# Last two feed-forward slices chunk by chunk, one down product over both, and the last output pieces on three engines

## The diff under test

In slices 0 to 5 the order stays, with four buffers for the squared relu instead of two. Slices 6 and 7 are done chunk by chunk: both up products of a chunk, then one down product that sums over both slices (8 sums of 8 products), added to `x1T` once. The norm of a chunk stands after the up products of the next one. VectorE scales the pieces of chunks 0 and 1 right after the chunk's additions, those of chunk 2 between the additions of chunk 3. There are eight output buffers, one for each channel block. Of the last chunk, VectorE scales pieces 0 to 4; for pieces 5 to 7 GpSimd multiplies by the norm, ScalarE by the gain, and ScalarE's queue stores them. The loads of the up and down weights of a slice are issued at different points. The new semaphores are left out of the diff.

```diff
@@ -153,7 +153,9 @@
         if groups[k][7]:
             ylast[k] = len(ylast)
     fin4_order = [(1, 0), (0, 4), (0, 0), (1, 1), (0, 5), (0, 1), (1, 2), (0, 6), (0, 2), (1, 3), (0, 7), (0, 3)]
-    NF = 32
+
+    ups = [(e8, I) for e8 in range(6) for I in range(4)] + [(e8, I) for I in range(4) for e8 in (6, 7)]
+    NF = 24
 
     st = contextlib.ExitStack()
     with st:
@@ -252,9 +254,9 @@
         fup = [at("fup%d" % i, 4096, BF16, OFF_C1 + (8 + 8 * i) * KB) for i in range(2)]
         fdn = [at("fdn0", 4096, BF16, OFF_W), at("fdn1", 4096, BF16, OFF_C1 + 24 * KB)]
         xres = [at("xres%d" % i, 512, F32, OFF_YN + 2 * KB * i) for i in range(7)]
-        aT = [at("aT%d" % i, 4 * 512, BF16, OFF_HP + 4 * KB * i) for i in range(2)]
-        rl = [at("rl%d" % i, 4 * 512, F32, OFF_HP + 8 * KB + 8 * KB * i) for i in range(2)]
-        ostg = [at("ostg%d" % i, 512, F32, OFF_HP + 24 * KB + 2 * KB * i) for i in range(4)]
+        aT = [at("aT%d" % i, 4 * 512, BF16, OFF_HP + 4 * KB * i) for i in range(4)]
+        rl = [at("rl%d" % i, 4 * 512, F32, OFF_HP + 16 * KB + 8 * KB * i) for i in range(2)]
+        ostg = [at("ostg%d" % i, 512, F32, OFF_YN + 2 * KB * i if i < 7 else OFF_B + 4 * KB) for i in range(8)]
         rs2 = at("rs2", 512, F32, OFF_B)
         tv2 = at("tv2", 512, F32, OFF_B + 2 * KB)
         pss = nc.alloc_psum_tensor("pss", [128, 8 * 512], F32)
@@ -584,6 +586,8 @@
                 w.wait_ge(a_ln2, m)
                 if m == 0:
                     w.wait_ge(v_m1, 64)
+                elif m >= 4:
+                    w.wait_ge(v_dn, 8 * (21 + m))
                 for kc in range(8):
                     w.wait_ge(a_sq2, 8 * m + kc + 1)
                     ins = e.matmul(ps(7), onesb[:], sq2[:, kc * 512:(kc + 1) * 512], start=kc == 0, stop=kc == 7)
@@ -608,7 +612,7 @@
                         norm2(I - 1)
 
             def ffn_up(n):
-                e8, I = divmod(n, 4)
+                e8, I = ups[n]
                 w.wait_ge(d_fup[e8 % 2], 16 * (e8 // 2 + 1))
                 for fc in range(4):
                     if n >= 1:
@@ -621,35 +625,45 @@
                                        start=kc == 0, stop=kc == 7)
                     ins.then_inc(p_up, 1)
 
-            def ffn_down(n, norm_of=None):
-                e8, I = divmod(n, 4)
-                w.wait_ge(d_fdn[e8 % 2], 16 * (e8 // 2 + 1))
+            def ffn_down(d):
+                parts = [d] if d < NF else [NF + 2 * (d - NF), NF + 2 * (d - NF) + 1]
                 for dc in range(8):
-                    m = 8 * n + dc
+                    m = 8 * d + dc
                     if m >= 4:
                         w.wait_ge(v_dn, m - 3)
                     elif m == 3:
                         w.wait_ge(a_ln2, 4)
-                    if dc == 3 and norm_of is not None:
-                        w.wait_ge(a_ln2, 5 + norm_of)
-                    for fc in range(4):
-                        w.wait_ge(g_a, 4 * n + fc + 1)
-                        ins = e.matmul(ps(4 + dc % 4), fdn[e8 % 2][:, fc * 1024 + dc * 128:fc * 1024 + (dc + 1) * 128], aT[n % 2][:, fc * 512:(fc + 1) * 512],
-                                       start=fc == 0, stop=fc == 3)
+                    if dc == 3 and d > NF:
+                        w.wait_ge(a_ln2, 4 + d - NF)
+                    for n in parts:
+                        e8 = ups[n][0]
+                        w.wait_ge(d_fdn[e8 % 2], 16 * (e8 // 2 + 1))
+                        for fc in range(4):
+                            w.wait_ge(g_a, 4 * n + fc + 1)
+                            ins = e.matmul(ps(4 + dc % 4), fdn[e8 % 2][:, fc * 1024 + dc * 128:fc * 1024 + (dc + 1) * 128], aT[n % 4][:, fc * 512:(fc + 1) * 512],
+                                           start=fc == 0 and n == parts[0], stop=fc == 3 and n == parts[-1])
                     ins.then_inc(p_dn, 1)
-                    if dc == 0 and norm_of is not None:
-                        w.wait_ge(v_dn, m)
-                        norm2(4 + norm_of)
 
             ffn_up(0)
             norm2(3)
-            for n in range(NF):
-                if n + 1 < NF:
-                    ffn_up(n + 1)
-                ffn_down(n, n - 29 if n >= 29 else None)
-            w.wait_ge(v_dn, 256)
+            for d in range(NF):
+                ffn_up(d + 1)
+                ffn_down(d)
+            ffn_up(25)
+            ffn_up(26)
+            ffn_down(24)
+            ffn_up(27)
+            ffn_up(28)
+            norm2(4)
+            ffn_down(25)
+            ffn_up(29)
+            ffn_up(30)
+            norm2(5)
+            ffn_down(26)
+            ffn_up(31)
+            norm2(6)
+            ffn_down(27)
             norm2(7)
-
 
         @block.scalar
         def _(e):
@@ -760,7 +774,7 @@
                     if m < 4:
                         w.wait_ge(v_x1, 8 * m + kc + 1)
                     else:
-                        w.wait_ge(v_dn, 8 * (24 + m) + kc + 1)
+                        w.wait_ge(v_dn, 8 * (20 + m) + kc + 1)
                     w.wait_ge(p_nrm2, m)
                     e.activation(out=sq2[:, kc * 512:(kc + 1) * 512], in_=xsl(kc, m % 4), func=AF.Square, scale=1.0 / 32.0).then_inc(a_sq2, 1)
 
@@ -785,14 +799,21 @@
                 squares2(I)
             relus(0)
             rstd2(3)
-            for n in range(NF):
-                if n + 1 < NF:
-                    relus(n + 1)
-                if n >= 29:
-                    rstd2(n - 25)
-                if n >= 28:
-                    squares2(n - 24)
+            for n in range(1, 27):
+                relus(n)
+            squares2(4)
+            for I in range(1, 4):
+                relus(25 + 2 * I)
+                if I < 3:
+                    relus(26 + 2 * I)
+                rstd2(3 + I)
+                squares2(4 + I)
             rstd2(7)
+            for kc in range(5, 8):
+                w.wait_ge(g_o, kc - 4)
+                e.activation(out=ostg[kc][:], in_=ostg[kc][:], func=AF.Identity, scale=gf(kc)).then_inc(a_o, 1)
+                w.wait_ge(a_o, kc - 4)
+                e.dma_start(out=out_d[3, :, kc * 512:(kc + 1) * 512], in_=ostg[kc][:]).then_inc(d_out[kc], 16)
 
         @block.vector
         def _(e):
@@ -985,11 +1006,10 @@
                                        op0=ALU.mult, op1=ALU.mult).then_inc(v_h2, 1)
 
             def out_piece(I, kc):
-                n = 8 * I + kc
                 w.wait_ge(a_rs2, I + 5)
-                w.wait_ge(v_dn, 8 * (28 + I) + kc + 1)
-                w.wait_ge(d_out[n % 4], 16 * (n // 4))
-                e.scalar_tensor_tensor(out=ostg[n % 4][:], in0=xsl(kc, I), scalar=gf(kc), in1=rs2[:], op0=ALU.mult, op1=ALU.mult).then_inc(v_o, 1)
+                w.wait_ge(v_dn, 8 * (24 + I) + kc + 1)
+                w.wait_ge(d_out[kc], 16 * I)
+                e.scalar_tensor_tensor(out=ostg[kc][:], in0=xsl(kc, I), scalar=gf(kc), in1=rs2[:], op0=ALU.mult, op1=ALU.mult).then_inc(v_o, 1)
 
             for I in range(4):
                 for dc in range(8):
@@ -1004,18 +1024,20 @@
                         h2_piece(I - 1, 2 * dc - 7)
             for kc in range(8):
                 h2_piece(3, kc)
-            for n in range(NF):
-                I = n % 4
+            for d in range(28):
+                I = d % 4
                 for dc in range(8):
-                    m = 8 * n + dc
+                    m = 8 * d + dc
                     w.wait_ge(p_dn, m + 1)
                     w.wait_ge(v_dn, m - 31)
                     e.tensor_tensor(xsl(dc, I), ps(4 + dc % 4), xsl(dc, I), ALU.add).then_inc(v_dn, 1)
-                    if n >= 29 and dc >= 1:
-                        out_piece(n - 29, dc - 1)
-                if n >= 29:
-                    out_piece(n - 29, 7)
-            for kc in range(8):
+                    if d == 27 and dc >= 1:
+                        out_piece(2, dc - 1)
+                if d == 24 or d == 25:
+                    for kc in range(8):
+                        out_piece(d - 24, kc)
+            out_piece(2, 7)
+            for kc in range(5):
                 out_piece(3, kc)
 
         @block.gpsimd
@@ -1100,30 +1122,41 @@
                     load(Wb[6][:], wmrg_d[6], d_Wb[6])
                     load(Wb[7][:], wmrg_d[7], d_Wb[7])
 
-            def ffn_load(e8):
+            def up_load(e8):
                 load(fup[e8 % 2][:], wup_d[e8], d_fup[e8 % 2])
+
+            def down_load(e8):
                 load(fdn[e8 % 2][:], wdn_d[e8], d_fdn[e8 % 2])
 
             def squared(n):
                 for fc in range(4):
                     r = rl[n % 2][:, fc * 512:(fc + 1) * 512]
                     w.wait_ge(a_rl, 4 * n + fc + 1)
-                    w.wait_ge(p_dn, 8 * (n - 1))
-                    e.tensor_tensor(aT[n % 2][:, fc * 512:(fc + 1) * 512], r, r, ALU.mult).then_inc(g_a, 1)
+                    w.wait_ge(p_dn, 8 * (n - 3) if n < 28 else 8 * (25 + (n - 28) // 2))
```

(41 more changed lines are left out.)

## The computation

```
def rmsnorm(x, g):
    xf = x.astype(jnp.float32)
    y = xf * lax.rsqrt(jnp.mean(xf * xf, axis=-1, keepdims=True) + EPS)
    return (y * g.astype(jnp.float32)).astype(x.dtype)
...
        h2 = rmsnorm(x, norm2_g[l])
        x = x + jnp.square(jax.nn.relu(h2 @ w_up[l])) @ w_down[l]
    return rmsnorm(x, normf_g)
```

## The kernel as it stood

| | before |
|---|---|
| time, median of 3 runs | 1229.0 us (1225.64 to 1243.13) |
| the profiled execution's own time | 1226.93 us |
| its span (core 4, the slowest) | 1225.2 us |
| spans of the 8 cores | 1219.7 to 1225.2 us |
| PE (TensorE) busy | 1146.8 us, 94% |
| VectorE busy | 494.8 us, 40% |
| ScalarE busy | 559.2 us, 46% |
| GpSimd busy | 235.2 us, 19% |
| PE, VectorE, granted clock, from 1120 to 1160 us | 40.00 of 40 us, 15.51 us, 1.00 |
| the same, from 1195 to 1210 us | 9.62 of 15 us, 12.08 us, 0.89 |
| the same, from 1210 to 1226 us | 2.96 of 16 us, 6.75 us, 0.52 |

### Profiler output for the unedited kernel

The page is one execution under the profiler, slowest core; times in us unless marked ns, Lnnn a source line. Parts: engine busy times, 40 slices in busy tenths (PEclk is TensorE's granted clock), DMA queues, the critical chain, the costliest instruction groups (busy, mean ns, idle before and its releaser), DMA issues.

```text
span 1225.2 us, 22675 instructions; the slowest of 8 cores (1219.7 to 1225.2 us)
## 1 busy us (share of the span) xinstructions
PE 1146.8 (94%) x8356; PEld 593.7 (48%) x8356; DVE 494.8 (40%) x784; ACT 559.2 (46%) x733; POOL 235.2 (19%) x237
## 2 busy tenths in 40 slices
PE   5787878999999999999999999999999999999994
PEld 2334434666666666554444444444444444444441
DVE  2345675333333332224222265544333443344456
ACT  3577534788888888883222243111111111111342
POOL 3101023200000000005222102332333233332220
PEclk8788879999999999999999999999999999999997
DMA  9953001201001004009200374021404040321025
GB/s 213 244 155 104 1 1 26 45 2 32 2 2 32 2 2 78 2 3 176 56 1 1 57 202 95 1 40 29 69 1 69 1 69 5 66 37 33 1 96 179
DMA packets 19514, 68.39 MB, mean 56 GB/s; under 512 B 3136, under 2 KB 3296, under 8 KB 14688
## 3 DMA queue, kind: packets, MB, share of 16 engines
q0 software_dynamic: 6592, 31.54, 15.5%
q1 hardware_dynamic: 12528, 35.36, 9.4%
q10 hardware_dynamic: 288, 0.03, 0.0%
HBM read 89.34 MB, written 8.98 MB: 80 GB/s over the span
## 4 chain that ended last, share of the span: by engine, by line
PE 87%; DMA 4%; DVE 3%; ACT 3%; issue 2%; POOL 0%; DVEq 0%; ACTq 0%; SPq 0%; POOLq 0%
PE pss L620 18%; PE pss L637 18%; PE pss L455 10%; PE pss L336 6%; PE pss L475 5%; PE pss L333 4%; PE pss L604 4%; PE pss L573 3%; PE pss L568 3%; DMA xbuf<-xown 3%; PE pss L533 2%; PE pss L528 2%; PE pss L499 2%; PE pss L352 2%; PE pss L360 2%
## 5 line engine op out<-in xcount | busy, mean ns | idle before, releaser
L1013 DVE TENSOR_TENSOR x1T<-pss,x1T 128x512 f32<-128x512 f32 x256 | 176.1, 691 | 249.3 <-PE pss L637 220.0
L737 ACT ACTIVATE PT<-pss 128x1024 bf16<-128x1024 f32 x224 | 225.2, 1024 | 40.1 <-PE pss L475 22.1
L780 ACT ACTIVATE rl<-pss 128x512 f32<-128x512 f32 x128 | 76.3, 597 | 334.4 <-PE pss L620 333.0
L620 PE MATMUL pss<-h2T,fup 128*128 128x512 bf16 x1024 | 226.2, 379 | 1.7 <-DVE x1T L1001 1.7
L637 PE MATMUL pss<-aT,fdn 128*128 128x512 bf16 x1024 | 227.0, 379 | 0.8 <-DVE x1T L1013 0.8
L1112 POOL TENSOR_TENSOR aT<-rl 128x512 bf16<-128x512 f32 x128 | 134.1, 1048 | 260.9 <-ACT rl L780 260.9
L620 PEld LDWEIGHTS pss<-h2T,fup 128*128 128x128 bf16 x1024 | 100.3, 98 | 122.6 <-issue 2.2
L637 PEld LDWEIGHTS pss<-aT,fdn 128*128 128x128 bf16 x1024 | 100.2, 98 | 122.4 <-issue 2.4
L475 PEld LDWEIGHTS pss<-V,PT 128*128 128x128 bf16 x2176 | 104.2, 98 | 54.7 <-issue 2.4
L475 PE MATMUL pss<-V,PT 128*128 128x65 bf16 x2176 | 118.7, 194 | 2.0 <-DVE yaT L954 2.0
L455 PE MATMUL pss<-QA,KA 86*128 86x512 bf16 (+3 forms) x320 | 86.2, 351 | 0.9 <-ACT PT L737 0.9
(11 more groups left out here) (148 smaller groups left out, 1260.8 us busy)
## 6 DMA issues: line engine op xcount, KB each, us to landing
xbuf<-xown SPq DMA_DIRECT2D x8, 1024.0 KB, 11.3
xbuf<-xprev SPq DMA_DIRECT2D x8, 1024.0 KB, 13.2
xres<-xown SPq DMA_DIRECT2D x32, 256.0 KB, 4.7
fup<-w_up POOLq DMA_DIRECT2D x8, 1024.0 KB, 9.9
fdn<-w_down POOLq DMA_DIRECT2D x8, 1024.0 KB, 15.2
out<-ostg SPq DMA_DIRECT2D x32, 256.0 KB, 2.2
Wb<-wmrg POOLq DMA_DIRECT2D x8, 768.0 KB, 16.5
Wp<-wpair POOLq DMA_DIRECT2D x12, 256.0 KB, 9.9
```

The source lines that it names most:

```text
L620: ins = e.matmul(ps(fc), fup[e8 % 2][:, kc * 512 + fc * 128:kc * 512 + (fc + 1) * 128], h2T[:, kc * T + I * 512:kc * T + (I + 1) * 512], s ...
L737: e.activation(out=PT[k % 3][:, :], in_=ps(sb, 2), func=AF.Exp, scale=0.125).then_inc(a_e, 1)
L780: e.activation(out=rl[n % 2][:, fc * 512:(fc + 1) * 512], in_=ps(fc), func=AF.Relu, scale=1.0).then_inc(a_rl, 1)
L1013: e.tensor_tensor(xsl(dc, I), ps(4 + dc % 4), xsl(dc, I), ALU.add).then_inc(v_dn, 1)
```

## Measured

Run time stayed within half a per cent, down by 0.42%.

The changed kernel takes 1223.62 us (median of 7 runs, 1221.92 to 1225.35) against 1229.0 before: ratio 0.9958, 95% interval 0.9943 to 0.9973. It is faster, by 5 us and not by 12.

A forecast was written before the change was run, and what follows sets the result against it. TensorE bounds the feed-forward stage, VectorE its end. Last down product at about 1203.3, first output piece 1206.9, then about 4.1 and a 3.1 us store: span 1214, 11 less; from median 1229.0 that gives 1217 us, range 1211 to 1225.

The forecast's parts named there:

- Its reason for a gain: End of feed-forward: a two-slice sum takes TensorE 1.73 us, more than VectorE's addition and output piece, so VectorE no longer bounds.
- From 1162.09 us there are 176 products up to the end of the last down product.: TensorE, end of feed-forward: at 0.216 us each they would end at 1200.1; before the change they ended at 1206.53.
- Two stalls of 1.6 us.: Output pieces of chunks 0 and 1: hand-over, eight pieces and one addition take 8.5 us against four sums in 6.9.
- addition, square and last norm product, about 1.8 us by estimate: Behind the last down product at about 1203.3; then 1.84 us to the first output piece, at 1206.9 instead of 1214.90.
- From the first piece of the last chunk to the end 7.2 us, VectorE's five pieces done sooner than GpSimd's three.: Last output: GpSimd's three pieces and one ScalarE scaling about 4.1 us, last store 3.1; VectorE's five pieces end sooner.
- The warning in the forecast: Chunks 1 and 2: longer TensorE stalls, clock falls, last 110 products take twice 0.216 us: 1241 us; slower by over 2%: 0.03.

## Afterwards

### Why the forecast had the direction and not the size

An output piece is VectorE's scaling of one channel block of a chunk by the norm; the times are those since the first up product, median of the 8 cores, where nothing else is said.

**What made the kernel faster** is that a down sum over two slices lasts 1.73 us on TensorE, longer than VectorE's addition and output piece together (1.26 us), where a sum over one slice lasts 0.86. With the sum of the last chunk alone cut in two again, and the pieces of chunk 2 between the second eight additions, the first piece of the last chunk came at 461.05 us after the first up product instead of 457.24, and the times showed no gain over the kernel before (ratio 0.9999, 0.9974 to 1.0024). That is 3.8 of the 6.3 us gained up to this piece. Of the 3.8, 2.4 are VectorE's lag: its last addition came 3.25 us after the last down product instead of 0.80. The other 1.4 are the eight products with ones behind it, which took 3.25 us instead of 1.89 at a lower granted clock (on core 6, 0.50 from 1209 to 1212 us). The other 2.5 us fit the trace (the last down product ended 2.3 us earlier, at 452.44 instead of 454.72): before, the norm of chunk 2 stood inside the last down product, where TensorE waited 2.76 us for additions and then took 3.42 us for eight products instead of 1.73; now it stands behind an up product, without a wait, and two new stalls of 1.01 and 1.08 us are paid: 2.76 + 1.69 - 2.09 = 2.4. This second part was not run alone, so its cause is argued and not shown. Eight output buffers alone, in the kernel before, brought 0.55 us by the trace and nothing that the times can show (1.0008, 0.9993 to 1.0023).

**The forecast** was 1217 us, 11 us less span, by a sum that ended 462.3 us after the first up product (1214.1 against 751.8 on the core that it was read from). Measured were 467.25, 5 us more. Its reason for a gain held: VectorE's addition and output piece no longer pace TensorE, and the last addition no longer lags. What failed is the sum behind it, in four terms. Two of them are a count and a length; the other two, 4.0 us together, counted on work side by side that did not run side by side.

- *"From 1162.09 us there are 176 products up to the end of the last down product."* A miscount: there are 160 of the feed-forward layer and three norms of 8, 184 in all. Dense, they end at 1201.8 and not 1200.1. 1.7 us too early.
- *Two stalls of 1.6 us.* They were 1.01 and 1.08 us. The forecast took 0.745 us for each of the eight pieces, the mean length of one record; but records of pieces back to back overlap, and eight take 5.39 us, 0.67 each. 1.1 us too late.
- *"addition, square and last norm product, about 1.8 us by estimate."* It took 2.98 us (from 1205.47 to 1208.45). The forecast let seven of the eight products run under the last addition. But the norm's bank of PSUM is that of the last sum, so all eight wait for that addition. 1.2 us too early. With the norm in another bank the stretch took 2.04 us, and the first piece came 0.9 us earlier, at 456.34 us.
- *From the first piece of the last chunk to the end 7.2 us, VectorE's five pieces done sooner than GpSimd's three.* It was 10.0, 2.8 us more. This is the largest error. The forecast priced GpSimd and VectorE as if each had SBUF to itself: 1.04 us for a product on GpSimd, 0.7 for a piece on VectorE. Together they take turns: five pieces on VectorE lasted 6.50 us, and they ended last. With all eight on VectorE they lasted 5.39 us, and the stretch 8.65 us. So the split is not a gain but a cost of 1.35 us.

Against the forecast, then, the last down product came 0.9 us late (1.7 by the miscount, less 1.1 by the stalls; 0.3 stay open), the norm took 1.2 us longer and the output 2.8, together 4.9.

The warning in the forecast, a longer stall with a fall of the clock, did not come: both stalls were near 1 us, and the granted clock stayed at 1.00 from 1120 to 1205 us (core 0).

### What to carry to other kernels

Before work is moved from VectorE to GpSimd, look at whether both read two operands from SBUF at that time; if so, price them one after the other (here, by estimate, three GpSimd products at 1.04 us, the length of its squares before, and five pieces at 0.67 make 6.5 us, and 6.50 were measured). When an engine trails TensorE at the end of a stage, try whether longer sums hide its follow-up work before adding buffers: here longer sums were worth 3.8 us up to the first piece, and buffers alone 0.55 us at the end, for the buffers were not what it waited for. And look at which PSUM bank the first operation of the next step writes: a bank that the last result still holds is a wait that no dependence of the data asks for.

### What the runs showed of the hardware

**VectorE and GpSimd take turns in SBUF.** A piece on VectorE (residual and norm from SBUF) is 0.67 us with GpSimd idle and 1.75 to 1.83 us beside a GpSimd multiplication; GpSimd's own goes from 1.26 us for the first to 1.71 us. With GpSimd multiplying two other tiles, nothing changed (6.50 us again). VectorE's additions of a down sum, one operand of which comes from PSUM, last 0.69 us beside GpSimd's squares as well: in the kernel before one runs from 1156.22 us while GpSimd works from 1156.08 to 1157.12 (core 4):

```profile
1156.08 1.04 POOL L1112 TENSOR_TENSOR aT<-rl 128x512 bf16<-128x512 f32 x1 [0.69 <-ACT rl L780]
1156.22 0.69 DVE L1013 TENSOR_TENSOR x1T<-pss,x1T 128x512 f32<-128x512 f32 x1 [7.08 <-PE pss L637]
```

The Trainium skill, "SBUF — State Buffer", section "Who interferes with whom", says that a VectorE instruction with at most one SBUF input, outside its two-port modes, does not contend with GpSimd. That addition agrees.

**The same idle time cost one core the clock and another not.** With the last chunk's sum cut in two again, every core's TensorE was idle for 3.50 us before the last norm. On core 6 the eight products then took 3.27 us, at a granted clock of 0.50 from 1209 to 1212 us, the lower of its two levels (1.2 and 2.4 GHz). On core 1 they took 1.89, at 1.00 from 1206 to 1208 us, and the first piece came 1.4 us earlier (459.68 against 461.07):

```profile
1206.11 1.89 PE L593 MATMUL pss<-sq,onesb 128*128 128x512 bf16 x8 [3.50 <-DVE x1T L1035]
```

With eight output buffers alone in the kernel before, two cores took 1.89 us and six 3.37 to 3.54 for the norm of chunk 2, after 2.75 to 2.80 us of idle on all. So a wait that brings TensorE's clock down costs more than its length, 1.3 to 1.7 us here for eight products, and whether it does differs from core to core. The changed kernel, idle for 1.05 to 1.10 us before the last norm, kept its clock (1.00 from 1206 to 1209 us on core 0) and took 1.89 us on all eight.
